# Two layers in one order of slots: block s of layer A beside block s-1 of layer B

## The edit

Time is cut into 5 stages of 40 slots. In stage s, layer A works on block s (16 slots V, 16 slots U and G, 8 slots output) while layer B works on block s-1, one channel tile every second slot from slot 12 on (from slot 4 on in the last stage, where A has nothing left). Every engine runs through the same list of slots.

```diff
+SLOTS = 40
+NSTAGE = 5
+def x_slot(m):
+    tb, c = m // NCB, m % NCB
+    return SLOTS * (tb + 1) + (12 if tb < 3 else 4) + 2 * c
+X_AT = by_slot((x_slot(m), m) for m in range(NB))
+XCB_AT = by_slot((x_slot(m) + 1, m) for m in range(NB))
+RI_AT = by_slot((x_slot(m) + 2, m) for m in range(NB))
+EXP_AT = by_slot((x_slot(m | 1) + 3, m) for m in range(NB))
+GB_AT = by_slot((x_slot(m | 1) + 4, m) for m in range(NB))
+SCAN_AT = by_slot((x_slot(m | 1) + 5, m) for m in range(NB))
+Y_AT = by_slot((x_slot(m | 1) + 6, m) for m in range(NB))
+OB_K = {0: (13, 14, 15, 15, 17, 17, 18, 18), 1: (5, 5, 7, 7, 9, 9, 11, 11)}
```

```diff
+    units = psum_units()
+    bank_of = {u: ps[2 + i % 6] for i, u in enumerate(units)}
+    before_of = {u: units[i - 6] for i, u in enumerate(units) if i >= 6}
...
+        for g in range(G_END):
+            s, k = g // SLOTS, g % SLOTS
+            if s < 4 and k < 16:
+                v_unit(s, k)
...
+            elif s < 4 and k < 32:
+                ug_unit(s, k - 16)
+                if k == 17:
+                    gating(s, 0)
+                if k >= 17:
+                    gating(s, k - 16)
+            elif s < 4:
+                outA_unit(s, k - 32)
+            for tb, j in AT_AT.get(g, ()):
+                transposes("A", tb, j)
+            for tb, j in BT_AT.get(g, ()):
+                transposes("B", tb, j)
+            for m in X_AT.get(g, ()):
+                x_tile(m)
+            for m in RI_AT.get(g, ()):
+                gates(m)
+            for m in GB_AT.get(g, ()):
+                g_tile(m)
+            for tb, i in OB_AT.get(g, ()):
+                outB_unit(tb, i)
```

```diff
-    stg = [A.take("stg%d" % i, [128, 8, 512], BF16) for i in range(4)]
-    woutA = A.take("woutA", [128, NCA, D], BF16)
-    woutB = B.take("woutB", [128, NCB, D], BF16)
+    stg = [R.take("stg%d" % i, [128, 4096], BF16) for i in range(4)]
...
-        in_=a_in_d[:, col:col + 512].rearrange("(k p) n -> p k n", p=128)
+                e.dma_start(out=stg[n % 4][:, :], in_=a_pk_d[p]).then_inc(d_stg[n % 4], 16)
```

The gating result overwrites the tile of `vn` it came from, and its last product stays on VectorE. The norm's scaling goes from GpSimd to ScalarE, in place; the square root of B is taken in pairs (before, in threes):

```diff
+                    e.tensor_tensor(out=vn[:, :, c2 * 128:(c2 + 1) * 128],
+                                    in0=TH[c2 % 2][:, :].rearrange("p (j t) -> p j t", j=4),
+                                    in1=GU[c2 % 2][:, :].rearrange("p (j t) -> p j t", j=4),
+                                    op=ALU.mult).then_inc(s_yT, 1)
...
-            e.tensor_scalar(out=xs[:, :], in0=xt[sl][:, :], scalar1=rstd[:, q:q + 1], scalar2=None,
-                            op0=ALU.mult).then_inc(s_xt, 1)
+            e.activation(out=xt[j][:, :], in_=xt[j][:, :], func=AF.Identity,
+                         scale=rstd[:, q:q + 1]).then_inc(s_xs, 1)
...
+            for m in GB_AT.get(g, ()):
+                w.wait_ge(s_a2, m + 1)
+                e.activation(out=AQ[m % 2][:, :], in_=AQ[m % 2][:, :], func=AF.Sqrt,
+                             scale=-0.0625, bias=sixt[:, 0:1]).then_inc(s_e, 1)
```

More of the change, by code:

```diff
@@ L45, in wait_ge, with chunk_list, chunk_end_slot, psum_units @@
             self.seen[id(sem)] = value
+def chunk_list():
+    out = []
+    for s in range(4):
+        out += [("V", s, nb) for nb in range(4)]
+        if s < 2:
+            out += [("UG", s, i) for i in range(8)]
+        else:
+            out += [("oB", s - 2, 0), ("oB", s - 2, 1), ("oB", s - 2, 2), ("UG", s, 0), ("oB", s - 2, 3)]
+            out += [("UG", s, i) for i in range(1, 8)]
+        out += [("O", s, i) for i in range(4)]
+    out += [("oB", 2, i) for i in range(4)]
+    return out
+CHUNKS = chunk_list()
+CHUNK_NO = {c: n for n, c in enumerate(CHUNKS)}
+def chunk_end_slot(c):
+    kind, s, i = c
+    if kind == "V":
+        return SLOTS * s + 4 * i + 3
+    if kind == "UG":
+        return SLOTS * s + 16 + 2 * i + 1
+    if kind == "O":
+        return SLOTS * s + 32 + 4 * (i // 2) + 3
+    return SLOTS * (s + 2) + OB_K[s == 2][4 * (i // 2) + 3]
+LOAD_AT = by_slot((max(chunk_end_slot(CHUNKS[k]) for k in range(n - 3)), n) for n in range(4, len(CHUNKS)))
+WIN_AT = {33: 0, 41: 1, 47: 2, 55: 3}
+def psum_units():
+    out = [("T", q, h) for q in range(4) for h in range(2)]
+    for g in range(G_END):
+        s, k = g // SLOTS, g % SLOTS
+        if s < 4 and k < 16:
+            out.append(("V", 16 * s + k))
+            if s == 0 and k == 4:
+                out += [("W", 0), ("W", 1)]
+            if s == 0 and k == 8:
+                out += [("RS", 0), ("RS", 1)]
+        elif s < 4 and k < 32:
+            u = 16 * s + k - 16
+            out += [("U", u), ("G", u)]
+            if k == 17:
+                out.append(("S", u - 1))
+            if k >= 17:
+                out.append(("S", u))
+        elif s < 4:
+            out.append(("O", 8 * s + k - 32))
+        for tb, j in AT_AT.get(g, ()):
+            out += [("T", norm_q("A", tb) + j, h) for h in range(2)]
+        for tb, j in BT_AT.get(g, ()):
+            out += [("T", norm_q("B", tb) + j, h) for h in range(2)]
+        for m in RI_AT.get(g, ()):
+            out += [("R", m), ("I", m)]
+        for m in GB_AT.get(g, ()):
+            out.append(("GB", m))
+        for tb, i in OB_AT.get(g, ()):
+            out.append(("oB", 8 * tb + i))
+    out += [("oB", 24 + i) for i in range(6)]
+    return out
 def build_program():
@@ L322, in sp_program @@
[L322 to L331, removed]
+        for s in range(NSTAGE):
+            if s >= 1:
+                for j in range(4):
+                    w.wait_ge(d_sp[j], 16 * s)
+                    w.wait_ge(d_sp[4 + j], 16 * s)
+                    if j < 2:
+                        w.wait_ge(d_sp[2 * j + 2], 16 * s)
+                        w.wait_ge(d_sp[2 * j + 3], 16 * s)
+                    if s < 4:
+                        transposed("A", s, j)
+                    else:
+                        w.wait_ge(d_out[j], 32)
+                    load("B", s - 1, j)
+            if s >= 2:
+                for j in range(4):
+                    transposed("B", s - 1, j)
+                    load("R", s - 2, j)
+                for j in range(4):
+                    store(s - 2, j)
+            if s == 0:
+                e.dma_start(out=nfw[:, :], in_=nfw_d.partition_broadcast(128)).then_inc(d_nfw, 16)
+            if s < 3:
+                for j in range(4):
+                    if s == 0:
+                        transposed("A", 0, j)
+                    elif s == 1:
+                        transposed("B", 0, j)
+                    else:
+                        w.wait_ge(d_out[j], 16 * (s - 1))
+                    load("A", s + 1, j)
+            if s < 4:
+                for u in (0, 1):
+                    if s >= 1:
+                        w.wait_ge(d_sp[6 + u], 16 * s)
+                    load_half(s, u)
+                for j in (0, 1):
+                    if s < 3:
+                        transposed("A", s + 1, j)
+                    else:
+                        w.wait_ge(d_out[j], 32)
+                    load_half(s, 2 + 2 * j)
+                    load_half(s, 3 + 2 * j)
+                for u in (0, 1):
+                    spill(s, u)
+                for u in (0, 1):
+                    w.wait_ge(d_sp[u], 16 * (s + 1))
+                    load_half(s, 6 + u)
+                for u in range(2, 8):
+                    spill(s, u)
@@ L332, in sp_program @@
+        for j in range(4):
+            w.wait_ge(d_out[j], 48)
+            load("R", 3, j)
+        for j in range(4):
+            store(3, j)
         for j in range(4):
@@ L446, in pool_program @@
-        for n in range(NB + 6):
-            tb, c = n // NCB, n % NCB
-            if 0 <= n - 5 < NB:
-                m = n - 5
+        for g in range(G_END):
+            s, k = g // SLOTS, g % SLOTS
+            for m in SCAN_AT.get(g, ()):
+                w.wait_ge(s_e, m + 1)
+                w.wait_ge(s_ix, m + 1)
+                e.tensor_tensor(out=THI[m % 4][:, :], in0=THI[m % 4][:, :], in1=AQ[m % 2][:, :],
+                                op=ALU.mult).then_inc(s_b, 1)
+            if s < 4 and k == 16:
+                w.wait_ge(s_lve, s + 1)
+                e.tensor_tensor(out=lrstd[:, :], in0=lve[:, :], in1=neg_half[:, :],
+                                op=ALU.pow).then_inc(s_lr, 1)
+            for m in EXP_AT.get(g, ()):
+                w.wait_ge(s_a, m + 1)
+                if m >= 2:
+                    w.wait_ge(s_b, m - 1)
+                e.tensor_tensor(out=AQ[m % 2][:, :], in0=AT[m % 4][:, :], in1=AT[m % 4][:, :],
+                                op=ALU.mult).then_inc(s_a2, 1)
+            for m in Y_AT.get(g, ()):
+                tb = m // NCB
@@ L486, in pe_program @@
+            if g in WIN_AT:
+                load_winB(WIN_AT[g])
+        for j in range(4):
+            final_rstd(3, j, 1)
     def pe_program(e):
         w = Waits(e)
-        def transposes(q, half, bank, done):
-            w.wait_ge(s_const, 2)
-            w.wait_ge(s_xt, q + 1)
-            for k in range(4):
-                dk = half * 4 + k
```

(157 more changed lines are left out.)

1004 lines of the change are left out of this document (397 added, 607 removed).

## The program it belongs to

```python
def chunked_sgu_mixer(h, w_in, ln_w, ln_b, w_s, b_s, w_out):      # layer A, width 2048
    u, v, g = jnp.split(h @ w_in, 3, axis=-1)
    u = gelu(u); v = layer_norm(gelu(v), ln_w, ln_b)              # v in chunks of 128 tokens, 8 groups
    s = jnp.einsum('gts,bnsgc->bntgc', tril(w_s), v) + b_s
    return (u * s * silu(g)) @ w_out

def rglru_mixer(h, ...):                                          # layer B, width 1536
    xb, g = jnp.split(h @ w_in, 2, axis=-1)
    xc = conv_b + causal_conv4(xb)
    r = sigmoid(xc @ gate_a + ba); i = sigmoid(xc @ gate_x + bx)  # per head of 128
    a = exp(-8 * r * softplus(-lam))
    b = sqrt(1 - a*a) * (i * xc)
    h_t = a_t * h_{t-1} + b_t                                     # along the sequence
    return (h * silu(g)) @ w_out

x = x + chunked_sgu_mixer(rms_norm(x, nw0))
x = x + rglru_mixer(rms_norm(x, nw1))
out = rms_norm(x, norm_f_w)
```

## Where the time went without the edit

| | before |
|---|---|
| median of 3 runs | 1005.91 us (1004.93 to 1006.58) |
| span of the profiled execution, slowest core | 1002.6 us (the cores: 990.5 to 1002.6) |
| TensorE (PE) busy | 814.8 us, 81% of the span |
| VectorE (DVE) busy | 627.6 us, 63% |
| ScalarE (ACT) busy | 422.9 us |
| GpSimd (POOL) busy | 381.2 us |
| scaling of the norm's rows on GpSimd (L369), 32 times | 91.4 us |
| moved by DMA | 109.20 MB |
| weight chunk of 1 MB, issue to landing | 14.3 us, 48 of them |
| store of x1 (`x<-xt`) and load of x or x1 (`xt<-x`) | 4.9 us and 6.3 us to landing |

### One profiled run, no edit

One profiled execution on the slowest core, in us unless ns is written; L12 is line 12 of the kernel. 1 busy time (PEld: TensorE's weight loads), 2 busy tenths in 40 slices (PEclk: granted clock), 3 DMA queues, 4 the chain that ended last, 5 costly groups with the idle time before them and its releaser, 6 DMA issues.

```text
span 1002.6 us, 13340 instructions; the slowest of 8 cores (990.5 to 1002.6 us)
## 1 busy us (share of the span) xinstructions
PE 814.8 (81%) x3820; PEld 380.9 (38%) x3820; DVE 627.6 (63%) x997; ACT 422.9 (42%) x709; POOL 381.2 (38%) x312
## 2 busy tenths in 40 slices
PE   2897979999999999999898157656896589659974
PEld 1443435444454444444444023223442234224431
DVE  1475643476534775347553058878688778887885
ACT  2222400334103340133410077876576747677751
POOL 5212032111322114212032056549564856555563
PEclk9999979999999999999999678877998789988998
DMA  9999999989939798497995921001001300021015
GB/s 188 153 124 189 156 164 185 184 109 139 156 125 156 119 137 137 147 152 108 170 177 132 250 73 42 1 1 63 22 23 42 106 1 23 21 85 42 22 42 189
DMA packets 66247, 109.20 MB, mean 109 GB/s; under 512 B 2304, under 2 KB 52608, under 8 KB 65408
## 3 DMA queue, kind: packets, MB, share of 16 engines
q0 software_dynamic: 53184, 64.75, 45.2%
q1 hardware_dynamic: 12992, 43.60, 12.5%
HBM read 156.31 MB, written 16.78 MB: 173 GB/s over the span
## 4 chain that ended last, share of the span: by engine, by line
PE 51%; DVE 18%; DMA 11%; issue 8%; ACT 5%; POOL 5%; DVEq 1%; ACTq 0%; POOLq 0%; SPq 0%
PE ps L528 11%; PE ps L597 11%; PE ps L580 8%; PE ps L573 8%; DVE XC L984 8%; DMA woutA<-a_w_out 4%; DVE THI L1012 4%; DMA stg<-a_w_in 4%; PE ps L495 3%; PE ps L646 3%; POOL xs L369 2%; PE ps L631 2%; PE ps L683 2%; DVE THI L1001 2%; PE ps L655 2%
## 5 line engine op out<-in xcount | busy, mean ns | idle before, releaser
L984 DVE SCALAR_TENSOR_TENSOR XC<-ps,par_sb,XC 128x511 f32<-128x511 f32 x144 | 107.6, 747 | 84.8 <-ACT halo L768 74.2
L345 POOL DMA_DIRECT2D stg<-a_w_in x48 | 43.0, 895 | 294.1 <-PE ps L573 152.0
L597 PE MATMUL ps<-woutA,yT 128*128 128x512 bf16 x512 | 122.1, 397 | 13.2 <-DVE yT L911 6.8
L580 PE MATMUL ps<-hT,stg 128*128 128x512 bf16 x512 | 123.1, 384 | 9.7 <-DMA stg<-a_w_in 9.7
L573 PE MATMUL ps<-hT,stg 128*128 128x512 bf16 x512 | 122.1, 382 | 4.3 <-ACT vn L735 3.6
L369 POOL TENSOR_SCALAR xs<-xt,rstd 128x1024 f32<-128x1024 f32 x32 | 91.4, 2855 | 83.4 <-PE ps L495 80.7
L735 ACT ACTIVATE vn<-ps 128x512 bf16<-128x512 f32 x64 | 38.1, 597 | 185.3 <-PE ps L528 185.3
L528 PE MATMUL ps<-stg,hT 128*128 128x512 bf16 x512 | 112.3, 381 | 0.0
L646 PE MATMUL ps<-hT,winB 128*128 128x512 bf16 x384 | 109.2, 436 | 1.4 <-DVE hT L836 1.4
L468 POOL TENSOR_TENSOR AQ<-AT 128x512 f32<-128x512 f32 x48 | 55.5, 1155 | 108.6 <-ACT AT L793 104.2
L655 PE MATMUL ps<-hT,winB 128*128 128x512 bf16 x384 | 93.3, 387 | 0.8 <-DVE TG L995 0.8
(11 more groups left out here) (85 smaller groups left out, 1229.7 us busy)
## 6 DMA issues: line engine op xcount, KB each, us to landing
stg<-a_w_in POOLq DMA_DIRECT2D x48, 1024.0 KB, 14.3
xt<-x SPq DMA_DIRECT2D x48, 512.0 KB, 6.3
x<-xt SPq DMA_DIRECT2D x16, 512.0 KB, 4.9
out<-xt SPq DMA_DIRECT2D x16, 512.0 KB, 2.7
winB<-b_in POOLq DMA_DIRECT2D x4, 1536.0 KB, 26.3
woutA<-a_w_out POOLq DMA_DIRECT2D x4, 1024.0 KB, 35.1
woutB<-b_out POOLq DMA_DIRECT2D x2, 1536.0 KB, 19.5
ws_raw<-a_w_s SPq DMA_DIRECT2D x1, 512.0 KB, 23.5
```

Source lines behind the costliest of these rows:

```text
L580: ins = e.matmul(ps[2 + cc % 2][:, :], lhsT=stg[iG % 4][:, dk, (cc % 4) * 128:(cc % 4 + 1) * 128], rhs=h[:, dk, :], start=(dk == 0), stop= ...
L597: ins = e.matmul(ps[6 + dh][:, :], lhsT=yT[:, cc, j * 128:(j + 1) * 128], rhs=woutA[:, cc, dh * 512:(dh + 1) * 512], start=(cc == 0), stop ...
L984: ins = e.scalar_tensor_tensor(out=XC[n % 2][:, sh:512], in0=ps[n % 2][:, 0:512 - sh], scalar=par[:, P_CW + k * 12 + c:P_CW + k * 12 + c + 1],
```

## A guess before measuring

TensorE bounds layer A, while in B it waits, so B's vector work goes under A's matmuls: 815 us of TensorE less 25 for the clock is 790, plus idle 23, 5, 48, 30, 25 and 10, makes 931 us (898 to 972).

## Measured

The edit cost 8.3% of the run time.

| | before | after |
|---|---|---|
| median of 4 runs | 1005.42 us | 1088.87 us (1084.87 to 1092.71) |
| ratio after to before | | 1.0829 (1.0799 to 1.0859) |
| profiled execution: its time, span of its slowest core | span 1002.6 us | 1087.15 us, span 1085.6 us |
| TensorE busy | 814.8 us | 827.6 us |
| moved by DMA | 109.20 MB | 136.46 MB |

The kernel became 8.3% slower.

A forecast was written before the change was run, and what follows sets the result against it.

The forecast's parts named there:

- What bounds each half: Kernel before: TensorE limits layer A (busy 87.7 of 90 us); in B TensorE waits, mostly for ScalarE's cast, 82.1 us in all.
- The transfers grow, but in larger rows: Whole kernel: the step on DMA traffic, claiming more transfers in larger rows, with no time of its own in the sum.
- Idle TensorE in stages 1 to 3: Stages 1 to 3: 48 us of TensorE idle for bank and engine waits and the crossings of stages.
- VectorE's load: Vector work under A's matmuls in stages 1 to 3: VectorE's 628 us should still fit, spread over nearly the same span.
- Stage 0: First stage: TensorE idle 23 us at the start, as in the kernel before, and 5 us in the rest.
- The hand-over of x1: Into stage 4: store and reload of x1, norm and transposes, now uncovered, 25 us of idle TensorE.
- The clock: B's matmuls: three quarters should run at layer A's clock, taking 25 us off TensorE's 815 us.
- the 790 expected: Whole kernel: TensorE's busy time in us, 815 less 25 for the better clock of B's matmuls.
- Stage 4: Last B block alone: 30 us idle as in B before, 25 for the hand-over into it, 10 at the tail.
- The rival named: Mixed slots of stages 1 to 3: coupling stretches 48 slots by 2 us each, transfers late, near 1030 us; slower 0.05.
- the table loads of ScalarE: ScalarE: more table loads at 1283 ns, as gelu, exp and square root alternate; it stays below TensorE.

## Review

### Why the prediction was wrong

The prediction was 931 us (898 to 972); measured were 1088.87 us, 8.3% above the kernel before.

The main cause: the change put the store and reload of x and x1 between the stages, beside a ring of weights that runs through the whole kernel, and both share the DMA engines. With all but the first four weight chunks left out (below: the ring off), the kernel took 1013.75 us, so 74 of the 83 us lost go with the weight transfers: 36 of them in stage 1, 13 and 12 in stages 2 and 3, 9 in the last stage, 5 in stage 0. TensorE waited for chunks themselves only 26.1 us in all; in the first crossing between stages it waited another 46 us behind the transfers of x and x1 (21.2 for the residual's x, 24.8 for the norm's rows), and ran at the lower clock behind these waits. There, without the ring, the two kinds of half stores land in 3.7 and 13.8 us instead of 24.5 and 27.8, and layer A's sixteen V slots take 55.8 us instead of 91.6. In the later crossings half stores land in 2.5 and 6.4 us even with the ring, and the V slots gain only 7 and 8 us without it.

Two limits of this. The issues of the chunks on GpSimd went with the chunks and were not separated. And the chunks were not left out of the kernel before, where TensorE waited 10.4 us for its own chunks and 6.3 us for the output weights, at a DMA share of 0.81 to 1.04 in layer A. That it could bear such a load is put down here to its eight buffers for x and to B's first norm coming after all of A; this is read from the program and was not tested.

Point by point:

- What bounds each half was right: A by TensorE, B by waits for ScalarE's cast behind the convolution. That wait did fall, from 82.1 to 34.1 us, and is gone from stages 1 to 3.
- "The transfers grow, but in larger rows": this is the step that failed first. The prediction gave the transfers no term in its sum, and the runs put them at 74 us. The larger rows do help (5.7 us of the 16 engines' time per MB with 11808 packets, in place of 7.0 with 53184, worked out from the share and the MB of the GpSimd queue), but the whole is not less: 44.0% of 1085.6 us against 45.2% of 1002.6 us. It is not the added traffic alone: without the 28 chunks of the output weights the kernel took 1077.84 us, 11 us less. Moving a load did not help either: with B's input weights issued 60 to 151 us earlier it took 1093.14 us, V slots 20 us shorter, stage 0 14 us longer.
- Idle TensorE in stages 1 to 3 was put at 48 us and was 144: 73 in the V slots, where the crossings lie, 60 in the mixed slots (layer A's gating beside layer B's tiles), 11 in the output slots. The mixed slots keep 57 us idle even with the ring off, so this is a second step that failed, apart from the transfers. VectorE's load is a part of that only: with the last gating product left out (47 us less on VectorE) the kernel took about 1074 us, 14 less. Giving that product to GpSimd made it 1131.64 us.
- Stage 0 was put at 28 us of idle time and had 40, of which 28.5 were waits for the first scaled rows.
- The hand-over of x1 had a term of its own once, 25 us before stage 4, and 22.7 us was measured there; the other three lay within the 48 us. They took 24.8, 7.3 and 8.0 us, and beside the first stand 21.2 us of waits for the residual's x. Length of the chain is not the point: with B's norm reading x instead of x1, early, the kernel took 1074.47 us, 14 less.
- The clock was to save 25 us by giving B's matmuls that of layer A. But behind the waits TensorE ran at its lower level: after one of 14.2 us, eight matmuls took 3.57 us in place of 1.89. The granted clock of stages 1 to 3 was 0.84 to 0.93, of stage 4 0.81, and TensorE was busy 827.6 us (with its missing records about 844) in place of the 790 expected; 820.4 with the ring off. This term failed too.
- Stage 4: 65 us of idle time were expected in it and the tail, 74 were measured. But B's last block with the end takes 180 us where it took 135 before, as it has no partner: 30 us pass from the end of A until its first tiles, and its tiles then come every 9.0 us (before 7.9). Only 9 of this 45 us go with the ring's transfers (171.6 us with the ring off).
- The rival named was the stretched mixed slots, at 2 us more each. They took 382 us for 48 slots, 8.0 us each where 6.5 were reckoned, and 7.7 with the ring off. So nearly three quarters of that stretch came true, and most of it is not the transfers' doing.

The transfers alone do not explain the miss. With the ring off the kernel is still 83 us above the 931 and outside the range: TensorE is then busy 30 us more than expected and idle 50 us more (191 for 141).

By parts, with the ring off: stage 0 is 2.6 us shorter than A's first block before (167.1 for 169.7); the three paired stages take 672.6 us where the blocks one after the other took 693.6, so 21 us less; the step from A to B saves 4.2; and the last stage gives 36.5 back. That leaves the kernel's span 8.7 us above that of the kernel before, which keeps its own ring in this comparison. With the norm's dependence off as well, the kernel is level with the one before (ratio 0.998). Why the mixed slots idle those 57 us stays open beyond VectorE's share (13 us less in these slots) and the table loads of ScalarE (35 us less work on ScalarE, no gain seen, in an interval of 12 us either way); how much six rotating banks cost was not tried.

### What to carry to other kernels

Before two phases are laid beside each other, list the transfers on the path of each crossing and ask what else is in the queues in that very stretch; a median time to landing from a quiet phase (here 4.9 us) says nothing of a crowded one (24.5 us). It seems better to keep the value that crosses, x1 here, in SBUF, and to spend the streaming on what can be loaded ahead; no run here tried it. An engine that is 97% busy in one phase leaves only the other phase's idle time to gain; subtract from it the first and last block, which find no partner, before believing in the sum (here the last block alone took 180 us where it took 135).

### What the runs showed of the hardware, unexpected

- A scan on VectorE takes 1.28 us beside an idle GpSimd and 2.35 us when a GpSimd product starts with it; the mean of B's scans rose from 1601 ns in the kernel before to 1886. In the kernel after, on VectorE and GpSimd:

```profile
352.89 1.28 DVE L1054 TENSOR_TENSOR_SCAN THI<-AT,hstate,THI 128x512 f32<-128x512 f32 x1
...
354.38 2.35 DVE L1054 TENSOR_TENSOR_SCAN THI<-AT,hstate,THI 128x512 f32<-128x512 f32 x1
354.39 1.26 POOL L546 TENSOR_TENSOR yTB<-THI,TG 128x512 bf16<-128x512 f32 x1 [4.48 <-DVE THI L1054]
```

  The Trainium skill (GPSIMD Engine Reference, 1. Specifications) names the SBUF interfaces as shared with VectorE, with contention when an instruction of VectorE has two SBUF inputs; the scan has two, and the trace agrees.
- A small store can take longer than a load four times its size: 256 KB at 24.5 and 27.8 us beside 1 MB chunks that land in 19.5 us in the same stretch.
